# Relevance products moved behind the first six projections, bias rows read with a step from a copied vector, key tiles of 128 and 16

### What is the reference?

```python
def first_block(...):                     # S = 512
    proj = jnp.matmul(h, w_in[i])
    q_a, c_kv, q_idx, k_idx, w_idx, qkv_b, gate_a, gate_b = _split_cols(proj)
...
    o_a = _dsa_branch(q_a, c_kv, q_idx, k_idx, w_idx, w_uk[i], w_uv[i], rel_bias)
    # score[q, k] = sum over 8 heads of w_idx[q, h] * relu(q_idx[q, h] . k_idx[k]), causal;
    # the 128 keys of the largest scores stay; bias[h, q, k] = rel_bias[bucket(q - k), h]
...
def _attend(qb, qpos, k, v, kpos):        # 8 heads, 96 dimensions, T = 528
    s = jnp.einsum('bqhd,bkhd->bhqk', qb, k).astype(jnp.float32) * scale
    mask = kpos[None, :] <= qpos[:, None]
    s = jnp.where(mask[None, None], s, NEG_INF)
    p = jax.nn.softmax(s, axis=-1).astype(v.dtype)
    return jnp.einsum('bhqk,bkhd->bqhd', p, v)
...
    scores = jnp.einsum('bhid,bhjd->bhij', q, k) * decay       # 4 heads, q and k 256 wide, v 512
    o = jnp.einsum('bhij,bhjv->bhiv', scores, v) + ...
```

### What was edited?

The 24 relevance products are issued four at a time behind each of the first six projections, into four PSUM banks and four buffers. DVE does part of the key choice of the first query tile between them, and POOL splits weight chunks between its cuts. The bias vector (8 heads of 640) is written to DRAM, copied there 128 times by a second transfer, and a third reads each partition's row with a start that moves back by one; the flip matrix and its products are gone. The key tiles of attention scores and of retention are (0, 128), (128, 128), (256, 128), (384, 128), (512, 16).

```diff
+KEY2 = [(P * i, P) for i in range(QT)] + [(SEQ, META)]
...
-        KEYS = [(106 * j, 106 if j < 4 else 104) for j in range(5)]
+        KEYS = [(P * j, P if j < 4 else META) for j in range(5)]
...
-                for n, (t, h) in enumerate((t, h) for t in range(1, QT) for h in range(HEADS)):
...
-                for h in range(HEADS):
-                    if h >= 2:
-                        pe.wait_ge(S["bias_flip"], w.next("bias_flip"))
-                    mm(ps[:, 4 + h % 2], FLIP, BIAS_FLIPPED[:, h], start=True, stop=True).then_inc(S["flip_done"], 1)
...
-                for _ in range(12):
-                    linear_split(HH, HL, IN_FIRST)
+                for c in range(12):
+                    linear_split(HH, HL, IN_FIRST)
+                    if c == 0:
+                        pe.wait_ge(S["bias_dram"], w.next("bias_dram", 1))
+                    relevance(range(EACH * c, min(EACH * c + EACH, len(RELS))))
...
+            def relevance(turns):
+                for n in turns:
+                    t, h = RELS[n]
+                    r = slice(HD * (h % 2), HD * (h % 2) + HD)
+                    if n >= 4:
+                        pe.wait_ge(S["rel_sb"], w.next("rel_sb"))
+                    mm(ps[:, 4 + n % 4, 0:P * (t + 1)], QI[r, h // 2, P * t:P * t + P], KI[r, 0:P * (t + 1)],
+                       start=True, stop=True).then_inc(S["rel_done"], 1)
...
                 def scores(h):
-                    for j, (c, kw) in enumerate(TOK2):
+                    for j, (c, kw) in enumerate(KEY2):
...
-                        if j:
-                            ins = mm(ps[:, n % 5, 0:P], MASKW[:, T2 - P:T2], IDENT, start=False, stop=True, skip_group_check=True)
+                        at = T2 - P - (first - c)
+                        ins = mm(ps[0:kw, n % 5, 0:kw], MASKW[0:kw, at:at + kw], IDENT[0:kw, 0:kw],
+                                 start=False, stop=True, skip_group_check=True)
...
+                    if n in (11, 15, 19):
+                        largest_keys(1, 5)
...
-                pool.dma_start(bias_scratch.ap(), BVEC).then_inc(S["bvec_out"], 16)
+                pool.dma_start(bias_vector.ap(), BVEC).then_inc(S["bvec_out"], 16)
+                low(8, IN_FIRST)
                 pool.wait_ge(S["bvec_out"], w.next("bvec_out", 16))
-                rows = bass.AP(bias_scratch, 0, [[1, P], [BIAS_W, HEADS], [1, SEQ]])
-                pool.dma_start(BIAS_FLIPPED, rows).then_inc(S["bias_rows"], 16)
-                pool.wait_ge(S["bias_rows"], w.next("bias_rows", 16))
+                every = bass.AP(bias_vector, 0, [[BIAS_W, HEADS], [0, P], [1, BIAS_W]])
+                pool.dma_start(bias_scratch.ap(), every).then_inc(S["bias_rep"], 16)
+                low(9, IN_FIRST)
+                rows = bass.AP(bias_scratch, P - 1, [[BIAS_W - 1, P], [P * BIAS_W, HEADS], [1, SEQ]])
...
                 for t in range(1, QT):
                     pool.wait_ge(S["rel_used"], w.next("rel_used", HEADS))
                     keep(SCORES[t][:, P * t:P * t + P], CAUSAL, LOW).then_inc(S["score_cut"], 1)
-                for n in range(8, 22):
+                    for n in (8 + 2 * t, 9 + 2 * t):
+                        low(n, IN_FIRST)
+                    if t == 1:
+                        pool.wait_ge(S["bias_rep"], w.next("bias_rep", 16))
+                        pool.dma_start(BIAS, rows).then_inc(S["bias_rows"], 16)
```

More of the change, by code:

```diff
@@ L102 @@
 TOK2 = [(0, META)] + [(META + P * i, P) for i in range(QT)]
+KEY2 = [(P * i, P) for i in range(QT)] + [(SEQ, META)]
+KEY2_AT = [sum(T2 - max(c, META) for c, _ in KEY2[:j]) for j in range(QT + 1)]
 BIAS_W = SEQ + P
@@ L169, in build @@
         V = sb("vectors", [P, N_VEC])
-        CM = sb("matrices", [P, 5, P])
+        CM = sb("matrices", [P, 4, P])
         R = sb("rstd", [P, T2])
         ps = ctx.enter_context(nc.psum_tensor("ps", [P, 8, 512], F32))
-        IDENT, ONES, FLIP, NTRI, NONES = (CM[:, j] for j in range(5))
+        IDENT, ONES, NTRI, NONES = (CM[:, j] for j in range(4))
         MEAN = NONES
@@ L197, in build @@
         TMP = 30208
-        REL = [area(TMP, 512), area(TMP + 512, 512)]
+        REL = [area(TMP + 512 * j, 512) for j in range(4)]
         LG = [area(TMP, 2, 512), area(TMP + 1024, 2, 512)]
@@ L203, in build @@
         MERGED = area(7168, DT, SEQ)
-        BIAS_FLIPPED = area(5120, HEADS, SEQ)
+        RELS = [(t, h) for t in range(1, QT) for h in range(HEADS)]
+        EACH = 4
         SPT = [area(19456, 2, 512), area(20480, 2, 512)]
@@ L310, in build @@
         ROPED, COS, SIN = area(28544, 2, N2), area(29600, N2), area(30128, N2)
-        RSC_OFF = [0, 512, 1024, 1408, 1664]
         DECAY = area(31104, 4, N2)
-        KEYS = [(106 * j, 106 if j < 4 else 104) for j in range(5)]
+        KEYS = [(P * j, P if j < 4 else META) for j in range(5)]
         KEYS_AT = [sum(T2 - max(c, META) for c, _ in KEYS[:j]) for j in range(5)]
@@ L321, in build @@
             tile_done act_evac dve_evac chunk_begun rel_done rel_sb rel_used score_sum score_cut score_mask
-            bias_vec bias_dram bias_rows bias_flip small_in logits smax expd diag tr pt o_done o_evac staged
-            z_done soft sp sp_masked c_done a_raw a_masked merged flip_done
+            bias_vec bias_dram bias_rows bias_rep small_in logits smax expd diag tr pt o_done o_evac staged
+            z_done soft sp sp_masked c_done a_raw a_masked merged
             route_done route_ev route_e rank_done table_in table_rows table iota_in gate_on sg
@@ L336, in build @@
         pair_rows = nc.dram_tensor("pair_rows", (PAIRED, D), F32, kind="Internal")
-        bias_scratch = nc.dram_tensor("bias_scratch", (HEADS, BIAS_W), F32, kind="Internal")
+        bias_vector = nc.dram_tensor("bias_vector", (HEADS, BIAS_W), F32, kind="Internal")
+        bias_scratch = nc.dram_tensor("bias_scratch", (HEADS, P, BIAS_W), F32, kind="Internal")
         B1 = slice(META, T2)
@@ L550, in body @@
                 ins.then_inc(S["bias_vec"], 1)
-                if w.counted("act_evac"):
-                    pe.wait_ge(S["act_evac"], w.value("act_evac"))
-                for n, (t, h) in enumerate((t, h) for t in range(1, QT) for h in range(HEADS)):
-                    if n == 0:
+                begin_stage("act_evac")
+                for c in range(12):
+                    linear_split(HH, HL, IN_FIRST)
+                    if c == 0:
                         pe.wait_ge(S["bias_dram"], w.next("bias_dram", 1))
[L557 to L563, removed]
-                for h in range(HEADS):
-                    if h >= 2:
-                        pe.wait_ge(S["bias_flip"], w.next("bias_flip"))
-                    mm(ps[:, 4 + h % 2], FLIP, BIAS_FLIPPED[:, h], start=True, stop=True).then_inc(S["flip_done"], 1)
-                pe.wait_ge(S["bias_flip"], w.next("bias_flip", 2))
-                begin_stage("act_evac")
-                for _ in range(12):
-                    linear_split(HH, HL, IN_FIRST)
+                    relevance(range(EACH * c, min(EACH * c + EACH, len(RELS))))
+                pe.wait_ge(S["rel_sb"], w.next("rel_sb", 4))
                 banks = [bank() for _ in range(QT)]
@@ L975, in value @@
                 def value(j):
-                    c, width = TOK2[j]
+                    c, width = KEY2[j]
                     if j >= 2:
@@ L1025, in outputs @@
                         ins = mm(ps[:, 5 + h % 2, first - META:SEQ], stationary(h, kw, j),
-                                 WIDE[h % 2][0:kw, RSC_OFF[j]:RSC_OFF[j] + T2 - first], start=j == 0, stop=True, skip_group_check=True)
+                                 WIDE[h % 2][0:kw, KEY2_AT[j]:KEY2_AT[j] + T2 - first], start=j == 0, stop=True, skip_group_check=True)
                     ins.then_inc(S["mla_o"], 1)
@@ L1396, in body @@
                 fn(BVEC[:, BIAS_W // 2:], ps[0:HEADS, 5, 0:BIAS_W // 2], ACT.Copy).then_inc(S["bias_dram"], 1)
[L1397 to L1405, removed]
                 for n, out in enumerate([x[:, j] for x in (QA, QB, KB) for j in range(4)]):
@@ L1408, in body @@
                     high(n + 8, place=IN_FIRST, slots=-1)
+                    for m in range(EACH * n, min(EACH * n + EACH, len(RELS))):
+                        act.wait_ge(S["rel_done"], w.next("rel_done"))
+                        if m >= 4:
+                            act.wait_ge(S["rel_used"], w.next("rel_used"))
+                        keys = P * (RELS[m][0] + 1)
+                        fn(REL[m % 4][:, 0:keys], ps[:, 4 + m % 4, 0:keys], ACT.Relu).then_inc(S["rel_sb"], 1)
+                w.count("rel_used", 4)
                 for n in (20, 21):
@@ L1568, in value @@
                 def value(j):
-                    width = TOK2[j][1]
+                    width = KEY2[j][1]
                     evac(VO[0:width, j].rearrange("p (a b c) -> p a b c", a=PAIRS, b=3)[:, :, 0:3:2],
@@ L1666, in exponentials @@
                             act.wait_ge(S["mla_o"], h - 1)
```

(37 more changed lines are left out.)

### What did one profiled run look like?

The page is one execution under the profiler, slowest core; times in us unless marked ns, Lnnn a source line. Parts: engine busy times, 40 slices in busy tenths (PEclk is TensorE's granted clock), DMA queues, the critical chain, the costliest instruction groups (busy, mean ns, idle before and its releaser), DMA issues.

```text
span 2469.3 us, 30143 instructions
## 1 busy us (share of the span) xinstructions
PE 2348.8 (95%) x11940; PEld 1722.2 (70%) x11940; DVE 873.0 (35%) x1322; ACT 763.5 (31%) x1136; POOL 745.6 (30%) x389
## 2 busy tenths in 40 slices
PE   7999999979999999989999999999999999999998
PEld 5585444763333368856899999979877676878875
DVE  2663412341111173552472063154000533721722
ACT  3324443321111143455322122243322334312212
POOL 3140011511111033312253444424433033544441
PEclk9699999989999999999999999999999999999999
DMA  4131111556889622200132322322322022333220
GB/s 154 60 94 60 47 34 35 202 200 233 357 358 380 283 78 82 84 9 18 60 103 78 93 86 85 94 86 88 94 84 77 9 82 63 104 92 94 94 93 35
DMA packets 68319, 275.47 MB, mean 112 GB/s; under 512 B 12488, under 2 KB 12616, under 8 KB 55920
## 3 DMA queue, kind: packets, MB, share of 16 engines
q1 hardware_dynamic: 59408, 259.61, 30.4%
q0 software_dynamic: 8512, 13.89, 1.6%
q10 hardware_dynamic: 288, 0.40, 0.1%
HBM read 321.02 MB, written 16.80 MB: 137 GB/s over the span
## 4 chain that ended last, share of the span: by engine, by line
PE 88%; issue 4%; DVE 3%; ACT 2%; POOL 2%; DMA 0%; DVEq 0%; POOLq 0%; SPq 0%; ACTq 0%
PE ps L854 18%; PE ps L871 16%; PE ps L1290 7%; PE ps L1062 5%; PE ps L505 4%; PE ps L1105 4%; PE ps L1312 3%; PE ps L1165 2%; PE ps L1251 2%; POOL weights_low L2582 2%; PE ps L1089 2%; PE ps L636 2%; PE ps L516 2%; PE ps L727 1%; PE ps L1229 1%
## 5 line engine op out<-in xcount | busy, mean ns | idle before, releaser
L2582 POOL TENSOR_TENSOR weights_low<-weights,parts 128x1024 fp32r<-128x1024 f32 x241 | 610.3, 2536 | 1044.8 <-ACT parts L1820 1044.7
L854 PE MATMUL ps<-parts 128*128 128x264 f32 x2384 | 452.0, 286 | 8.1 <-DVE parts L2095 6.9
L871 PE MATMUL ps<-parts 128*128 128x512 f32 x1344 | 419.7, 393 | 9.0 <-DVE parts L2095 6.8
L1820 ACT ACTIVATE parts<-weights 128x1024 fp32r<-128x1024 f32 x241 | 252.6, 1055 | 429.5 <-PE ps L854 146.6
L854 PEld LDWEIGHTS ps<-parts 128*128 128x128 f32 x2384 | 376.7, 190 | 8.7 <-issue 8.7
L854 PE MATMUL ps<-parts,weights_low 128*128 128x264 f32 x1120 | 319.5, 285 | 0.0
L871 PEld LDWEIGHTS ps<-parts 128*128 128x128 f32 x1344 | 254.1, 189 | 65.7 <-issue 10.3
L871 PE MATMUL ps<-parts,weights_low 128*128 128x512 f32 x672 | 264.2, 393 | 0.0
L854 PEld LDWEIGHTS ps<-parts,weights_low 128*128 128x128 f32 x1120 | 213.3, 190 | 0.0
L1290 PE MATMUL ps<-area,normed 128*64 128x512 f32 x752 | 171.5, 598 | 1.6 <-DVE normed L2282 1.6
L2095 DVE TENSOR_TENSOR parts<-normed,parts 128x528 f32 (+1 forms) x64 | 150.7, 2354 | 9.6 <-DVE normed L2094 2.1
(11 more groups left out here) (439 smaller groups left out, 3566.7 us busy)
## 6 DMA issues: line engine op xcount, KB each, us to landing
weights<-in_weights SPq DMA_DIRECT2D x283, 512.0 KB, 3.5
area<-in_experts SPq DMA_DIRECT2D x141, 1024.0 KB
area<-pair_rows SPq DMA_DIRECT2D x4, 1024.0 KB, 7.9
residual<-in_x SPq DMA_DIRECT2D x4, 512.0 KB, 7.0
area<-bias_scratch POOLq DMA_DIRECT2D x1, 2048.0 KB, 9.8
token_rows<-area SPq DMA_DIRECT2D x1, 2048.0 KB, 6.6
out_tiles<-residual SPq DMA_DIRECT2D x4, 512.0 KB, 2.8
area<-in_decay POOLq DMA_DIRECT2D x2, 528.0 KB, 4.0
```

The costliest lines, as they stand in the source:

```text
L854: ins = mm(ps[:, b + h, 0:HALF], wt[:, k], x[m * DT + k][:, HALF * h:HALF * h + HALF], start=m == k == j == 0, stop=m == chunks - 1 and k ...
L871: ins = mm(ps[:, b], wt[:, k], x[:, m * DT + k, first:first + SEQ], start=m == k == j == 0, stop=m == chunks - 1 and k == DT - 1 and j == 2)
L1820: fn(high_slot(n, place), RING[:, n % SLOTS], ACT.Copy).then_inc(S["w_hi"], 1)
L2582: g.tensor_tensor(RING_LOW[:, n % SLOTS], RING[:, n % SLOTS], high_slot(n, place), ALU.subtract).then_inc(S["w_lo"], 1)
```

### How long did it take before?

| | before |
|---|---|
| time, median of 3 (lowest to highest) | 2471.94 us (2470.92 to 2472.74) |
| the profiled execution's own time | 2471.07 us |
| its span in the trace | 2469.3 us |
| PE busy | 2348.8 us, 95% |
| DVE, ACT, POOL busy | 873.0, 763.5, 745.6 us |
| mean granted TensorE clock | 0.973 of full speed |
| chain of work that ended last | PE 88%, issue 4%, DVE 3%, ACT 2%, POOL 2% |

### What happened to the run time?

The edit saved 1.4% of the run time.

The changed kernel takes 2438.07 us (median of 4, 2437.32 to 2438.64) beside 2471.56 us for the kernel before in the same runs: a ratio of 0.9864, 95% interval 0.9852 to 0.9876, or 33.5 us less. The profiled span is 2436.9 us (before 2469.3, 32.4 us more). PE is busy 2321.0 us of it, DVE 876.7, ACT 754.6, POOL 747.6.

The account below looks back on a forecast made before the run. The prediction took PE to bound all three places, busy 95% of the span. Savings of 24 us (relevance and bias), 9 (attention key tiles) and 7.5 (retention key tiles), about 41 us, gave 2431 us, range 2419 to 2447.

Parts of the forecast that it names:

- Relevance and bias: From the first relevance product to the first projection: 37.5 us shrink by 10 and 3, about 24 us saved.
- the relevance products, priced at 10 us: Behind projections the 24 products need no wait for their bank and take about 10 us at full clock, not 27.
- the half clock under the first projection: The first projection will run partly at half clock, since the stretches ahead of it vanish; priced at 3 us.
- Attention key tiles: Attention scores, outputs and mask: 880 columns fewer a head, 11.7 us over 8 heads, counted as 9 us saved.
- Retention key tiles: Retention score and output products: 5280 columns fewer over 4 heads, 8.8 us, counted as 7.5 us saved.
- the discount for products of 16 columns: Attention and retention: 16 columns can't cover the weight load behind, so 11.7 us counts as 9, 8.8 as 7.5.
- The way to the other side: First eight projections: late weight parts stall each by 6 us; with smaller tile savings about 2478 us; slower given 0.03.

### Why was the prediction right, and where it was not?

The prediction put the time at 2431 us (2419 to 2447) and the gain at 41 us; measured are 2438.07 us and 33.5 us. The time lies in the range, but not because each term was right. Against the 40.5 us of its three terms the traces show 2.4 us more, 0.4 and 6.5 us less, and 3.6 us lost where nothing was changed, 32.4 us in all. Its terms one by one.

**Relevance and bias, predicted 24 us, measured 26.4.** This is the main cause of the outcome: PE reaches the first attention at 179.4 us instead of 205.8. The sizes were right: the relevance products, priced at 10 us, take 9.4 and put the projections off by 10.3, and the half clock under the first projection, priced at 3 us, costs 2.3. (10.3 = 45.2 us from the first to the seventh projection's start, less six times 5.44 us for an undisturbed projection and 2.3 for the clock.) The reason given was only half right. The prediction credited the place behind the projections with the missing waits and the full clock. With the kernel before given four PSUM banks and buffers alone, and nothing moved, the relevance products took 12.6 us instead of 27 and the kernel 2459.02 us, 12.3 us less. With four banks, no flip products, and the relevance ahead of the projections, it took 2436.51 us, the same as the changed kernel within the interval; PE was 2.0 us behind it at the last projection. With the products behind the projections but in two banks, PE lost 11.1 us there, and the kernel took 2446.57 us. From the first relevance product to the first projection the time goes from 37.5 us to 24.0 by four banks and on to 12.5 without the flip products, so 13.5 us go to the banks and 11.5 to the flips with the waits around them; the place is worth at most 2 us. With two banks the place is worth more: the products behind the projections brought 15.3 us, of which 10.3 are the stretch of the flips and 0.4 were there before, so some 4.6 us are left, an estimate, as no run parts the two. There the pauses behind a projection (1.3 us) left the clock at full. The long half clock before was a consequence of the waits: in two banks PE paused at every second product and the granted clock stayed at 0.50 until 103 us (kernel before):

```profile
71.00:98.00 27.00, 23.89 (x48) 10.15 (x48) 12.75 (x22) 10.24 (x25) 2.53 (x6) 0.50 0.23 80
98.30:103.00 4.70, 4.49 (x6) 1.84 (x7) 4.42 (x12) 1.35 (x3) 0.29 (x1) 0.50 0.00 0
```

With four banks it rose at 75 or 76 us, wherever the products stood.

**Attention key tiles, predicted 9 us, measured 8.6.** The 9 us were 11.7 us by columns, less 2.7 for products of 16 columns. From the first meta product of the attention to its last output product PE needs 58.0 us instead of 66.6. Windows over this stretch, of the changed kernel and of the kernel before:

```profile
1071.00:1130.50 59.50, 59.31 (x296) 41.34 (x297) 9.97 (x17) 30.16 (x69) 4.65 (x2) 0.94 0.00 1
```

```profile
1093.00:1162.00 69.00, 68.83 (x290) 39.94 (x291) 10.59 (x18) 34.05 (x70) 4.66 (x2) 0.98 0.01 1
```

The mean clock fell from 0.98 to 0.94: 59.5 x 0.06 - 69.0 x 0.02, about 2 us by this estimate, were gained on top and paid back in one more short stretch of half clock. So the tiles themselves were worth 10 to 11 us, the 2.7 us taken off were too much here, and that 8.6 comes so near 9 is in part luck.

**Retention key tiles, predicted 7.5 us, measured 1.0.** This step failed. The count of columns was right (1344 instead of 1564 in each round), and PE is the limit (busy 66.0 of 66.4 us). But the discount for products of 16 columns, 1.3 us in all, was far too small, and it was put on the wrong side of the product. The new tile gives 24 products with a side of 16 where the kernel before had none, and five output products, 2.66 us before, still took 2.65 us where the columns alone ask for 2.24, at 1.67 ns a column (from 1.04 us for a product of 512 columns and 0.36 us for one of 104 in the kernel before). With the stationary side of that tile widened to 128 keys and the moving side left at 16 columns, they took 2.37 us and the retention 62.3 us instead of 66.4. With tiles of 72 keys in place of 128 and 16 they took 2.41 us, the retention 61.7 us and the kernel 2431.10 us. So about 0.28 of the 0.41 us come from the narrow stationary side and only 0.13 us from the short moving side, the one that the prediction named. (Rates: 0.41 = 2.65 - 1344 x 1.67 ns; 0.28 = 2.65 - 2.37.) The 0.28 us are lost in three places: 0.09 on the way into the 16-row product, 0.10 between its two matmul instructions and 0.08 on the way out. It is the 16 rows that cost, in the 16 output products; in the score products a stationary side of 16 columns cost nothing (0.41 us for a head's last tile, 0.49 us with 128 columns). The Trainium skill says on the page "TensorEngine Tiling (Array Packing)", Key Properties, that changing the tiling mode drains TensorE. If a product of 16 rows runs in one of that page's modes of 32 rows, which no run shows, the 0.09 and 0.08 us agree with that; the 0.10 us between its halves is no change of mode, and its cause stays open. In the attention the kernel before already had a tile of 16, with 512 columns, so there only the mask product of 16 columns was a new one; that fits the same edit paying there, though no run took it apart.

**What the prediction left out.** Between the first attention and the second block's, where nothing was changed, 4.4 us were given back: 0.7 ahead of the router, 2.1 in it, 1.0 in the experts and 0.7 behind them. The half clock lasted 30.7 us over the router's end and the experts' start, 23.9 us before. In the layers behind the attention 0.9 us came back. It seems to be a matter of where the kernel stands when the clock falls: the changed kernel with the relevance products ahead of the projections, 2 us later on, had 23.9 us again, while the kernel with only the relevance part had 30.7. Of eight kernels with the same work there, three met 30.7 us (25.7 to 27.3 us ahead of the kernel before) and five 23.9, one of these 27.6 us ahead; so the lead alone doesn't tell which it will be, and the cause isn't shown. DVE's key choice ended at 167.5 us, 3 us ahead of the last product of the projections (170.5), and the copy in DRAM took 19.4 us with its rows not needed until the attention at 179 us; both as predicted, and neither delayed PE. The way to the other side that the prediction feared most, weight parts that come late and stall the first eight projections by 6 us each, did not occur: PE waited for no other engine until the twelve projections were done at 148 us.

### What carries over to other kernels?

When PE waits for an evacuation at every second product, count the banks before moving the work: four instead of two brought here about half of what the whole rearrangement did, and ended the half clock with it. When tiles are cut anew, price a product with 16 rows on its stationary side by its place between wide ones and not by its columns: two tiles of 72 beat 128 and 16 by 4.7 us although they compute more. A gain of tens of microseconds shifts all that follows against the clock's ups and downs, here with 4.4 us given back in one run and 2.9 us gained in another, so read a term's worth from its own stretch of the trace and not from the total.

### What did the runs show of the hardware that was not expected?

Two products with stationary sides of 64 rows, from the two halves of the partitions, run side by side: four of 512 moving columns took 1.99 us at full clock in the changed kernel, 0.50 us each; one after the other, at 1.67 ns a column, they would take 3.4 us by estimate.

DVE was held up by POOL once both worked in the same stretch. A multiplication of 256 columns by a scalar took 0.35 us in the kernel before, with POOL idle; in the changed kernel it came 0.23 us after POOL's subtraction and ended 0.15 us behind it (timeline, other engines left out, first the kernel before):

```profile
72.99 0.35 DVE L1938 TENSOR_SCALAR area<-area,small 128x256 f32<-128x256 f32 x1 [2.56 <-ACT area L1401]
```

```profile
79.53 2.40 POOL L2597 TENSOR_TENSOR weights_low<-weights,parts 128x1024 fp32r<-128x1024 f32 x1 [8.00 <-ACT parts L1818]
79.76 2.32 DVE L1945 TENSOR_SCALAR area<-area,small 128x256 f32<-128x256 f32 x1 [9.81 <-ACT area L1405]
```

The Trainium skill, "SBUF — State Buffer", SBUF: two separate sides, describes a port pair that a GpSimd instruction, or a DVE instruction of certain kinds, holds exclusively from its start to its end; the 2.32 us agree with such a hold. DVE had the time to spare here: PE did not wait for it, so it cost nothing.
